# The last two own-projection parts between decode tiles, and the cache gathered in four portions, in a decoder layer on eight cores

## The chip, the cores and the metric

One Trainium2 chip, all 8 of its cores, one launch. Every core runs the same program on its own data. The metric is the device time in microseconds of the slowest core, as the median of several runs of one program; lower is better.

## What is computed

One step of a decoder layer, in float32, for a prompt of 1024 tokens and for 8 sequences that each add one token to a past of 8192. Core c takes 128 prompt tokens (with a halo of 2, and 16 columns ahead of it for the pooling) and decode sequence c. Cut to what matters here:

```
h = rms_norm(x, g_mix);  u_pool, c_q, c_kv, k_pe = split(h @ w_in)     # 512, 384, 256, 32 columns
pool_out = pool_mix(u_pool)              # trailing means over 2/4/8/16 positions, minus the token, a linear map
q = rms_norm(rope(rms_norm(c_q) @ w_uq)) # 8 heads of 64 + 32
ckv, kpe = rms_norm(c_kv), rope(k_pe)
decode:  for each page of the past (page_table): k = rms_norm([ckv @ w_uk, kpe]); s = q . k; softmax; ctx += p @ ckv
prompt:  causal attention over the same kinds of keys
x = x + [rms_norm(pool_out), rms_norm(attn)] @ w_o
x = x + (silu(causal_dwconv(h2 @ w_gate)) * (h2 @ w_up)) @ w_down      # d_ff 2816
```

The first 7 x 128 columns of `w_in` (3 parts for `c_q`, 4 for `u_pool`) make the "own projection". The past of a sequence is 64 tiles of 128 tokens, scattered over pages.

## The kernel before

The work is ordered by hand: each engine has its own list of instructions, and engines meet only at semaphores (`s["name"]`, waited for with `wait_ge`). An engine works its list strictly in order, so what stands behind a waiting instruction waits too.

**Start (TensorE, L596 to L626).** Sums of x squared; own parts 0 to 2 (c_q), half of part 3; the sums for the norm of c_q (L607); the rest of part 3, part 4; then the query matmuls L619 (3 groups of heads, 24 products of 131 columns in all); three quarters of part 5; L624, the sums of squares of the decode token's query; the rest of part 5, and part 6. A part is 8 matmuls (L592), written to a PSUM bank of its own (parts 5 and 6 share bank 6), and `keep_own` on VectorE (L1268) takes it to SBUF. A float32 matmul shows as two records in the trace.

**The decode query.** ScalarE copies the query groups out of PSUM (L1016), squares the decode column of all heads (L1019) and makes a first guess of the root (L998, L999); `newton_rsqrt` (L149, on VectorE, called `root`) refines it; VectorE builds `q_dec` and `q_pe` (`dec_ready`). TensorE multiplies it into the latent space (L700, 16 matmuls of 2 columns); ScalarE and VectorE split the result into a high and a low part (L1062, L1328), the last 4 columns of `wk_hi` and `wk_lo` in each half, and `q_dec_set` opens the decode loop.

**The decode loop (L705).** For each tile t of 128 tokens of the past: `turn(t + 2)` transposes the tile's latents (L663 to L665; L663, the rotary keys, for every fourth tile), ScalarE and VectorE make a high and a low part of it (`c_high` L1042, `c_low` L1309), `keys(t)` multiplies them by the key weights (L673, 12 matmuls), ScalarE squares (`key_squares`) and VectorE sums (`key_sums`). Tiles 0 to 2 are turned ahead of the loop. Three query sums (L633) stand behind keys(6), keys(10) and keys(14) (`Q_SUMS_AT`), the new token's latents behind keys(22) and keys(26).

**The cache.** The tiles lie in `cache`, 8 blocks of 8 tiles, 128 rows of 9216 bytes each. POOL gathers one block by one indirect DMA (L458), on its own queue. Block 0 is issued when `w_uq` and `q_rope` have landed (`uq_in`), blocks 1 to 7 one behind the other when the last own weights have landed. `GATHER_LOAD` says which blocks share a semaphore: block 0 alone, 1 and 2, 3 and 4, 5 to 7. `turn` of a block's first tile waits for its semaphore (L654). Behind the gathers POOL has the squares of the queries (`q_sq`, L464), the pooling sums (L468 to L474), the scaling of `w_lat` (L477), the queries' root (L481 to L487, `q_ready`) and the pooling differences.

**SP's queue** issues the plain DMAs in order: x, constants, own weights 0 to 3 (512 KB each), `w_uq` (1536 KB) and `q_rope`, own weights 4, `w_uk`, `w_ukT`, `ident` (1088 KB together), own weights 5 and 6; then it waits for gather 0 (L381) and issues `w_lat` and seven constants (3.0 MB together); then it waits for `q_ready` and issues the first `x_nat` and `xT` blocks (four of 512 KB).

**Memory.** `w_own` holds the 7 parts at `late_at` by column order, the region in which the decode loop's tiles (`c_hi`, `c_lo`, `wk_hi`, `wk_lo`, `sq_d`) lie later. `hT`, which every own part reads, shares its place with `q_sq`.

Behind the decode loop come the prompt's latents, the decode softmax, the prompt's keys, values and attention, the output projection and the gated MLP with its streamed weights.

Of the kernel before, what the change touches and what calls it, by code (L numbers as in the profile page):

```python
# [26 lines left out]
P = 128  # L27
D = 1024
DC = D // P
# [133 lines left out]
def build(nc, io, stack):  # L163
# [113 lines left out]
    w_own = o.place("w_own", [P, OC, DC * P])  # L277
# [30 lines left out]
        x_squared x_summed own_guessed h_ready own_done own_kept cq_squared cq_summed cq_normed  # L308
# [14 lines left out]
    own_in = [sem(f"own_in{n}") for n in range(OC)]  # L323
# [18 lines left out]
    own_out = lambda n: bank(n + 1)[:, own_cols(n)] if n < OC - 2 else bank(OC - 1)[:, (n - OC + 2) * UW:(n - OC + 3) * UW]  # L342
# [13 lines left out]
    def _(sp):  # L356
# [4 lines left out]
        def own_weights(n):  # L361
            c = OWN_ORDER[n]
            if n == 0:

                half = DC * P // 2
                sp.dma_start(w_own[:, c, 0:half], io["w_own"][c][:, 0:half]).then_inc(s["first_in"], 16)
                sp.dma_start(w_own[:, c, half:], io["w_own"][c][:, half:]).then_inc(own_in[n], 16)
            else:
                sp.dma_start(w_own[:, c, :], io["w_own"][c]).then_inc(own_in[n], 16)

        for n in range(QC + 1):
# [66 lines left out]
    def _(pool):  # L438
# [12 lines left out]

        pool.wait_ge(s["index_set"], 1)
        pool.wait_ge(s["uq_in"], 32)
        for c in range(CHUNKS):
            if c == 1:
                pool.wait_ge(own_in[OC - 1], 16)
            at = bass.IndirectOffsetOnAxis(ap=index[:, c:c + 1], axis=0)
            nc.gpsimd.indirect_dma_start(cache[:, c, :], None, io["cache"], at).then_inc(slot_in[GATHER_LOAD[c]], 16)  # L458
# [1230 lines left out]
```

## Time and profile before

| | us |
|---|---|
| median of 3 runs | 410.92 |
| lowest and highest of them | 409.88, 421.98 |
| the profiled execution, as timed | 413.42 |
| its span (slowest core, 7) | 411.5 |
| spans of the 8 cores | 401.3 to 411.5 |
| TensorE busy in that span | 390.1 (95%) |
| VectorE, ScalarE, GpSimd busy | 242.9, 164.6, 101.1 |

The profiled execution's own time is 1.9 us more than its span, which runs from the first to the last instruction of core 7. All times inside it count from that core's first instruction; another core's from its own. PE is TensorE, DVE is VectorE, ACT is ScalarE, POOL is GpSimd, and SPq is SP's queue of DMA issues. A name such as L673 is line 673 of the kernel before.

### The profile page before, as it was taken

Reading aid. Unit: us, or ns where it says so; the run is one execution under the profiler, and the core shown is the slowest. Engines: PE = TensorE matmul, PEld = TensorE weight load, DVE = VectorE, ACT = ScalarE, POOL = GpSimd, SP = SyncE. Lnnn points to the kernel's source line nnn. Section 1 sums busy time; section 2 is a strip of 40 time slices with the busy share of each in tenths; the row PEclk is TensorE's granted clock in tenths of the full one; section 3 lists DMA queues with packets and bytes.
Section 4 is the critical chain, followed back from the end, with each engine's and each line's share of the span. In section 5 each row is a group of like instructions: output and inputs, shape, how many; then the busy total and the mean of one; then the engine's idle time right before and its main releaser. Section 6 shows DMA issues by size and latency. Waiting matters only on the chain.

```text
span 411.5 us, 8361 instructions; the slowest of 8 cores (401.3 to 411.5 us)
## 1 busy us (share of the span) xinstructions
PE 390.1 (95%) x3250; PEld 365.2 (89%) x3250; DVE 242.9 (59%) x612; ACT 164.6 (40%) x449; POOL 101.1 (25%) x123
## 2 busy tenths in 40 slices
PE   5785899999999999999999898999999999999996
PEld 5785799999999999999698465599999999999996
DVE  2411485665777676699977146626588888882000
ACT  3101357646877776585348354442211111110000
POOL 2006710293141123275612123312011011110000
PEclk9969599999999999999999999999999999999999
DMA  7988995008123200630000009969889887668910
GB/s 189 337 282 266 328 331 184 2 0 211 36 87 107 83 2 0 189 121 1 21 0 2 0 4 288 321 222 312 293 279 294 275 302 249 189 210 247 312 36 19
DMA packets 15129, 68.19 MB, mean 166 GB/s; under 512 B 2017, under 2 KB 3793, under 8 KB 10993
## 3 DMA queue, kind: packets, MB, share of 16 engines
q1 hardware_dynamic: 13762, 58.01, 44.7%
q0 software_dynamic: 1328, 9.65, 7.0%
q8 instruction: 26, 0.43, 0.4%
q14 instruction: 13, 0.11, 0.1%
HBM read 66.87 MB, written 0.78 MB: 164 GB/s over the span
## 4 chain that ended last, share of the span: by engine, by line
PE 84%; issue 7%; DMA 3%; POOL 2%; SPq 1%; DVE 1%; ACT 1%; POOLq 0%; DVEq 0%
PE banks L673 23%; PE banks L952 10%; PE banks L986 10%; PE banks L960 10%; PE banks L872 4%; DMA w_own<-in_w_own 3%; PE banks L817 3%; PE banks L741 2%; PE banks L742 2%; PE banks L831 2%; PE banks L745 2%; PE banks L664 2%; PE banks L772 2%; PE banks L665 2%; POOL probs L547 2%
## 5 line engine op out<-in xcount | busy, mean ns | idle before, releaser
L673 PE MATMUL banks<-wk_hi,c_hi 128*128 128x260 f32 x260 | 58.6, 307 | 0.5 <-DVE q_rot L1330 0.5
L673 PE MATMUL banks<-wk_hi,c_lo 128*128 128x260 f32 x260 | 53.0, 286 | 0.0
L673 PE MATMUL banks<-wk_lo,c_hi 128*128 128x260 f32 x260 | 52.8, 285 | 0.0
L1334 DVE TENSOR_REDUCE d_ss<-sq_d 128x8 f32<-128x512 f32 x65 | 44.4, 682 | 4.2 <-ACT sq_d L1072 1.8
L952 PE MATMUL banks<-h2T,ring 128*128 128x131 f32 x352 | 43.4, 275 | 0.4 <-DVE x1T L1519 0.4
L960 PE MATMUL banks<-h2T,ring 128*128 128x129 f32 x352 | 42.9, 275 | 0.0
L1318 DVE TENSOR_TENSOR c_lo<-banks,c_hi 128x256 fp32r<-128x256 f32 x65 | 27.3, 421 | 24.9 <-ACT c_hi L1051 24.8
L952 PEld LDWEIGHTS banks<-h2T,ring 128*128 128x128 f32 x352 | 41.4, 190 | 0.6 <-DVE x1T L1519 0.6
L673 PEld LDWEIGHTS banks<-wk_hi,c_hi 128*128 128x128 f32 x260 | 40.3, 192 | 1.0 <-DVE q_rot L1330 0.9
L960 PEld LDWEIGHTS banks<-h2T,ring 128*128 128x128 f32 x352 | 41.0, 191 | 0.0
L673 PEld LDWEIGHTS banks<-wk_lo,c_hi 128*128 128x128 f32 x260 | 40.8, 192 | 0.0
L673 PEld LDWEIGHTS banks<-wk_hi,c_lo 128*128 128x128 f32 x260 | 40.5, 190 | 0.0
L1072 ACT ACTIVATE sq_d<-banks 128x512 f32<-128x512 f32 x65 | 38.9, 599 | 1.9 <-PE banks L673 1.9
L986 PE MATMUL banks<-gT,ring 128*128 128x129 f32 x352 | 39.5, 274 | 0.0
L986 PEld LDWEIGHTS banks<-gT,ring 128*128 128x128 f32 x352 | 39.4, 191 | 0.0
L1051 ACT ACTIVATE c_hi<-banks 128x256 fp32r<-128x256 f32 x65 | 24.8, 384 | 25.3 <-PE banks L665 25.2
L1241 ACT ACTIVATE sig<-acc 128x129 f32<-128x129 f32 x22 | 6.9, 312 | 62.7 <-DVE acc L1542 62.7
L573 POOL TENSOR_TENSOR normed<-acc,ffn_root 128x129 f32<-128x129 f32 x22 | 9.1, 412 | 73.2 <-DVE acc L1542 73.2
L516 POOL TENSOR_TENSOR x_lo<-xT,x_hi 128x1024 fp32r<-128x1024 f32 x8 | 19.7, 2478 | 21.0 <-ACT x_hi L1091 21.0
L1561 DVE TENSOR_TENSOR x1T<-x1T,banks 128x129 f32<-128x129 f32 x8 | 2.3, 290 | 34.4 <-PE banks L986 34.4
L1548 DVE RECIPROCAL sig<-sig 128x129 f32<-128x129 f32 x22 | 21.1, 958 | 0.0
L592 PE MATMUL banks<-hT,w_own 128*128 128x147 f32 (+1 forms) x112 | 17.4, 319 | 3.6 <-DMA w_own<-in_w_own 3.6
(329 smaller groups left out, 767.7 us busy)
## 6 DMA issues: line engine op xcount, KB each, us to landing
ring<-in_w_gu SPq DMA_DIRECT2D x22, 1024.0 KB, 6.8
ring<-in_w_down SPq DMA_DIRECT2D x16, 704.0 KB, 5.5
x_nat<-in_x_nat SPq DMA_DIRECT2D x8, 512.0 KB, 3.4
xT<-in_xT SPq DMA_DIRECT2D x8, 512.0 KB, 4.4
w_o<-in_w_o SPq DMA_DIRECT2D x7, 512.0 KB, 9.2
w_own<-in_w_own SPq DMA_DIRECT2D x6, 512.0 KB, 12.0
w_uq<-in_w_uq SPq DMA_DIRECT2D x1, 1536.0 KB, 12.8
w_lat<-in_w_lat SPq DMA_DIRECT2D x1, 1152.0 KB
```

The costliest lines, as they stand in the source:

```text
L516: nc.gpsimd.tensor_tensor(x_lo[i % X_BUFS][:], xT[i % X_BUFS][:], x_hi[:, i % 2].bitcast(F32), ALU.subtract).then_inc(s["x_lo_set"], 1)
L592: last = nc.tensor.matmul(own_out(n), w_own[:, OWN_ORDER[n], k * P:(k + 1) * P], hT[:, k, own_cols(n)], start=(k == 0), stop=(k == DC - 1))
L673: last = nc.tensor.matmul(keys_of(t)[:, a, 0:SCORED], x[:, t % 3, ck, :], w[:, ck, a, :], start=(n == 0), stop=(n == len(terms) - 1))
L872: last = nc.tensor.matmul(bank(O_BANK[d % O_BANKS])[:, 0:T], w_out(d)[:, k * P:(k + 1) * P], mixT[:, k, :], start=(k == 0), stop=(k == DC ...
L952: last = nc.tensor.matmul(bank(GATE_BANK(f))[:, 0:T], w[:, 0, k, :], h2T[:, k, :], start=(k == 0), stop=(k == DC - 1))
L960: last = nc.tensor.matmul(bank(UP_BANK(f))[:, 0:YW], w[:, 1, k, :], h2T[:, k, HALO:T], start=(k == 0), stop=(k == DC - 1))
L986: last = nc.tensor.matmul(bank(6 + d % 2)[:, 0:YW], ring[:, n % RING, j * P:(j + 1) * P], gT[:, f, :], start=(f == 0), stop=(f == FC - 1))
L1051: run(c_hi[:, t % 3], bank(t % 2)[:, 0:2 * P].rearrange("p (c n) -> p c n", c=2), copy).then_inc(s["hi_done"], 1)
L1072: run(sq_d[:, t % 2, :].rearrange("p (a n) -> p a n", a=2), keys_of(t)[:, :, 0:SCORED - NH // 2], square).then_inc(s["squared"], 1)
L1318: tt(c_lo[:, t % 3], bank(t % 2)[:, 0:2 * P].rearrange("p (c n) -> p c n", c=2), c_hi[:, t % 3].bitcast(F32), ALU.subtract)\
L1334: vec.tensor_reduce(d_ss[:, t, :], sq_d[:, t % 2, :].rearrange("p (h d) -> p h d", d=DN), AX.X, ALU.add).then_inc(s["summed"], 1)
L1548: step(vec.reciprocal(z, z))
```

## The change

Five things are done in one. (1) Own weights 4 are loaded ahead of `w_uq`; `ident`, `w_ukT`, `w_uk` follow `q_rope`, and the own weights 5 and 6 come last, into the place of the cache's last block. (2) The decode column's squares are taken from PSUM, group by group, ahead of the copy, and L624 stands straight behind the query matmuls. (3) Own parts 5 and 6 leave the start and stand behind keys(1) and keys(2), in bank 7; `keep_own` for them stands at t = 4 of VectorE's loop, and what reads the result or overwrites `hT` (POOL's `q_sq` and sums) waits for it. (4) The gathers: block 0 as before; block 1 behind the last own weights; block 2 ahead of the scaling of `w_lat`, blocks 3 and 4 behind it; blocks 5 to 7 behind `q_ready`. Blocks 1 and 2 have a semaphore each. The query sums move from tiles 6, 10, 14 to 8, 12, 16, and VectorE's two rotations of the queries from t = 5, 6 to 7, 8. (5) `newton_rsqrt` has four operations instead of five, and no self-wait behind the first.

```diff
-EARLY_POOL = 2
-GATHER_LOAD = (0, 1, 1, 2, 2, 3, 3, 3)
-Q_SUMS_AT, NEW_AT, TOKENS_AT, HALO_AT, ROTARY_AT = 6, 22, 34, 44, 38
+EARLY = QC + 2
+GATHER_LOAD = (0, 1, 2, 3, 3, 4, 4, 4)
+Q_SUMS_AT, NEW_AT, TOKENS_AT, HALO_AT, ROTARY_AT = 8, 22, 34, 44, 38
...
-    step(eng.tensor_scalar(out, sums, 1.0 / n, EPS, ALU.mult, ALU.add))
-    step(eng.tensor_tensor(tmp, guess, guess, ALU.mult))
+    eng.tensor_scalar(out, sums, 1.0 / n, EPS, ALU.mult, ALU.add)
+    step(eng.scalar_tensor_tensor(out=tmp, in0=guess, scalar=-0.5, in1=guess, op0=ALU.mult, op1=ALU.mult))
     step(eng.tensor_tensor(tmp, tmp, out, ALU.mult))
-    step(eng.tensor_scalar(tmp, tmp, -0.5, 1.5, ALU.mult, ALU.add))
-    return eng.tensor_tensor(out, tmp, guess, ALU.mult)
+    return eng.scalar_tensor_tensor(out=out, in0=tmp, scalar=1.5, in1=guess, op0=ALU.add, op1=ALU.mult)
...
-    w_own = o.place("w_own", [P, OC, DC * P])
+    w_own = o.place("w_own", [P, EARLY, DC * P])
+    w_own_late = Area(nc, wide_at + 4 * (CHUNKS - 1) * PER * LAT, wide_end).place("w_own_late", [P, OC - EARLY, DC * P])
+    own_weight = lambda n: w_own[:, n, :] if n < EARLY else w_own_late[:, n - EARLY, :]
...
-        for n in range(QC + 1):
+        for n in range(EARLY):
             own_weights(n)
         for dst, name in ((w_uq[:], "w_uq"), (q_rope[DN:P], "q_rope")):
             sp.dma_start(dst, io[name]).then_inc(s["uq_in"], 16)
-        own_weights(QC + 1)
-        for dst, name in ((w_uk[:], "w_uk"), (w_ukT[:], "w_ukT"), (ident[:], "ident")):
+        for dst, name in ((ident[:], "ident"), (w_ukT[:], "w_ukT"), (w_uk[:], "w_uk")):
             sp.dma_start(dst, io[name]).then_inc(s["uk_in"], 16)
-        for n in range(QC + 2, OC):
+        for n in range(EARLY, OC):
             own_weights(n)
...
+        def gather(chunks):
+            for c in chunks:
+                at = bass.IndirectOffsetOnAxis(ap=index[:, c:c + 1], axis=0)
+                nc.gpsimd.indirect_dma_start(cache[:, c, :], None, io["cache"], at).then_inc(slot_in[GATHER_LOAD[c]], 16)
         pool.wait_ge(s["index_set"], 1)
         pool.wait_ge(s["uq_in"], 32)
-        for c in range(CHUNKS):
-            if c == 1:
-                pool.wait_ge(own_in[OC - 1], 16)
...
+        gather(range(1))
+        pool.wait_ge(own_in[EARLY], 16 * (OC - EARLY))
+        gather(range(1, 2))
-        pool.wait_ge(s["q_kept"], len(GROUPS) + 1)
+        pool.wait_ge(s["q_kept"], len(GROUPS))
         pool.wait_ge(s["q_swapped"], len(GROUPS))
-        pool.wait_ge(s["own_done"], OC)
+        pool.wait_ge(s["own_kept"], OC)
         pool.wait_ge(s["dec_ready"], 1)
...
         pool.wait_ge(s["lat_w_in"], 16)
+        gather(range(2, 3))
         nc.gpsimd.tensor_tensor(w_lat[:], w_lat[:], many("g_mix").unsqueeze(2).to_broadcast([P, DC, LAT]), ALU.mult)\
             .then_inc(s["w_lat_scaled"], 1)
+        gather(range(3, 5))
...
         nc.gpsimd.tensor_tensor(qT[0:DH], q_raw[:], q_root[:], ALU.mult).then_inc(s["q_ready"], 1)
+        gather(range(5, CHUNKS))
...
-        own_part(5, range(3 * DC // 4))
-        pe.wait_ge(s["q_kept"], len(GROUPS) + 1)
+        pe.wait_ge(s["own_squared"], 1 + len(GROUPS))
         nc.tensor.matmul(bank(7)[0:DH, 0:NH], ones[0:DH, 0:DH], dec_sq[:], start=True, stop=True).then_inc(s["dec_done"], 1)
-        own_part(5, range(3 * DC // 4, DC))
-        own_part(6)
...
-        pe.wait_ge(s["own_kept"], OC)
+        pe.wait_ge(s["own_kept"], EARLY)
         turn(2)
...
             keys(t)
+            if t in (1, 2):
+                own_part(EARLY + t - 1)
...
-        for g in range(len(GROUPS)):
+        for g, (h0, n) in enumerate(GROUPS):
             act.wait_ge(s["q_done"], g + 1)
+            run(dec_sq[:, h0:h0 + n], by_head(bank(Q_BANK[g])[0:DH], g)[:, :, DEC], square).then_inc(s["own_squared"], 1)
             run(group_heads(q_raw, g), by_head(bank(Q_BANK[g])[0:DH], g), copy).then_inc(s["q_kept"], 1)
-        act.wait_ge(s["q_kept"], len(GROUPS))
-        run(dec_sq[:], q_raw[:, :, DEC], square).then_inc(s["q_kept"], 1)
...
+            if t == 4:
+                dve.wait_ge(s["own_done"], OC)
+                for n in range(EARLY, OC):
+                    keep_own(n)
             if t >= 3:
                 key_sums(t - 3)
-            if t == 5:
+            if t == 7:
...
-            if t == 6:
+            if t == 8:
```

## Rows read from the trace of the kernel before

**Rows 1.** The page's first line, and a core of the view of the cores.

```profile
span 411.5 us, 8361 instructions; the slowest of 8 cores (401.3 to 411.5 us)
...
core 0: 403.8 us, clock 0.990
```

**Rows 2.** TensorE's waits, core 7, 100 us to the end: total, times, longest.

```profile
PE banks L883 <- POOL probs L547: 2.0, 3, 0.9
...
PE banks L952 <- DVE x1T L1519: 0.4, 1, 0.4
```

**Rows 3.** Timeline of TensorE, core 7: start, length, line, idle time before it.

```profile
17.26 1.16 PE L592 MATMUL banks<-hT,w_own 128*128 128x147 f32 x8
21.77 4.29 PE L592 MATMUL banks<-hT,w_own 128*128 128x147 f32 x16 [3.34 <-DMA w_own<-in_w_own]
...
32.02 1.66 PE L592 MATMUL banks<-hT,w_own 128*128 128x147 f32 x12
33.51 0.26 PE L624 MATMUL banks<-dec_sq,ones 96*96 96x8 f32 x2
33.63 2.75 PE L592 MATMUL banks<-hT,w_own 128*128 128x147 f32 x20
...
42.57 3.57 PE L700 MATMUL banks<-q_dec,w_ukT 128*128 128x2 f32 x16 [5.65 <-DVE q_pe L1302]
...
47.18 0.80 PE L673 MATMUL banks<-wk_hi,c_hi 128*128 128x260 f32 x2 [0.51 <-DVE q_rot L1330]
...
52.43 0.27 PE L663 MATMUL banks<-ident,cache 128*128 128x128 f32 x1
...
59.39 0.27 PE L663 MATMUL banks<-ident,cache 128*128 128x128 f32 x1
```

**Rows 4.** Timeline of TensorE, core 0.

```profile
36.46 1.84 PE L700 MATMUL banks<-q_dec,w_ukT 128*128 128x2 f32 x16
...
42.33 0.27 PE L663 MATMUL banks<-ident,cache 128*128 128x128 f32 x1
...
51.60 0.30 PE L663 MATMUL banks<-ident,cache 128*128 128x128 f32 x1 [2.13 <-issue]
```

**Rows 5.** Timeline of ScalarE, cores 7 (two rows), 0 and 6.

```profile
32.21 0.39 ACT L1016 ACTIVATE q_raw<-banks 96x262 f32<-96x262 f32 x1 [0.85 <-PE banks L619]
...
40.25 0.26 ACT L998 ACTIVATE dec_guess<-banks,eps 96x8 f32<-96x8 f32 x1 [7.40 <-remote]
...
33.51 0.26 ACT L998 ACTIVATE dec_guess<-banks,eps 96x8 f32<-96x8 f32 x1 [0.96 <-PE banks L624]
...
42.74 0.28 ACT L1050 ACTIVATE r_hi<-banks 128x128 fp32r<-128x128 f32 x1 [9.73 <-remote]
```

**Rows 6.** Timeline of SP's queue and POOL, core 7; last row: POOL, core 0.

```profile
30.71 0.33 SPq L382 DMA_DIRECT2D w_lat<-in_w_lat  x1
...
19.95 1.26 POOL L458 DMA_INDIRECT cache<-in_cache,index  x1 [17.09 <-DMA q_rope<-in_q_rope]
30.75 0.97 POOL L458 DMA_INDIRECT cache<-in_cache,index  x1 [9.54 <-DMA w_own<-in_w_own]
...
43.28 2.29 POOL L464 TENSOR_TENSOR q_sq<-q_raw 96x1048 f32<-96x1048 f32 x1 [4.32 <-remote]
...
49.44 4.03 POOL L477 TENSOR_TENSOR w_lat<-w_lat,cols 128x2304 f32<-128x2304 f32 x1
...
89.09 2.44 POOL L487 TENSOR_TENSOR qT<-q_raw,q_root 96x1048 f32<-96x1048 f32 x1
...
31.61 0.97 POOL L458 DMA_INDIRECT cache<-in_cache,index  x1 [9.64 <-DMA w_own<-in_w_own]
```

**Rows 7.** Windows, cores 7 and 0: busy by engine; last: granted clock, DMA share, GB/s.

```profile
20.00:30.00 10.00, 8.23 (x47) 8.24 (x48) 1.78 (x6) 0.50 (x1) 1.21 (x1) 0.66 0.90 310
...
45.00:50.00 5.00, 4.49 (x21) 4.09 (x21) 1.16 (x4) 1.21 (x5) 4.61 (x8) 0.50 0.98 328
...
50.00:55.00 5.00, 3.40 (x25) 3.07 (x26) 4.77 (x7) 1.64 (x6) 1.41 (x1) 1.00 1.01 319
```

More of the change, by code:

```diff
@@ L307, in build @@
         ones_set index_set
-        x_squared x_summed own_guessed h_ready own_done own_kept cq_squared cq_summed cq_normed
+        x_squared x_summed own_guessed h_ready own_done own_kept own_squared cq_summed cq_normed
         q_done q_kept q_swapped dec_done dec_ready q_squared q_summed q_guessed q_ready q_spun halo_q
@@ L322, in build @@
     s = {n: sem(n) for n in names}
-    own_in = [sem(f"own_in{n}") for n in range(OC)]
+    own_in = [sem(f"own_in{n}") for n in range(EARLY + 1)]
     slot_in = [sem(f"slot_in{n}") for n in range(max(GATHER_LOAD) + 1)]
@@ L365, in own_weights @@
                 half = DC * P // 2
-                sp.dma_start(w_own[:, c, 0:half], io["w_own"][c][:, 0:half]).then_inc(s["first_in"], 16)
-                sp.dma_start(w_own[:, c, half:], io["w_own"][c][:, half:]).then_inc(own_in[n], 16)
-            else:
-                sp.dma_start(w_own[:, c, :], io["w_own"][c]).then_inc(own_in[n], 16)
-        for n in range(QC + 1):
+                sp.dma_start(own_weight(n)[:, 0:half], io["w_own"][c][:, 0:half]).then_inc(s["first_in"], 16)
+                sp.dma_start(own_weight(n)[:, half:], io["w_own"][c][:, half:]).then_inc(own_in[n], 16)
+            else:
+                sp.dma_start(own_weight(n), io["w_own"][c]).then_inc(own_in[min(n, EARLY)], 16)
+        for n in range(EARLY):
             own_weights(n)
@@ L468, in _ @@
         nc.gpsimd.tensor_copy(usT[:, :, 0:HIST], many("state_pool").rearrange("p (g r) -> p g r", g=NG))
-        pool.wait_ge(s["own_kept"], OC)
         step(nc.gpsimd.tensor_copy(usT[:, :, HIST], uT[:, :, PRE + DEC]))
@@ L591, in own_part @@
                     pe.wait_ge(s["h_ready"], k + 1)
-                last = nc.tensor.matmul(own_out(n), w_own[:, OWN_ORDER[n], k * P:(k + 1) * P], hT[:, k, own_cols(n)], start=(k == 0), stop=(k == DC - 1))
+                last = nc.tensor.matmul(own_out(n), own_weight(n)[:, k * P:(k + 1) * P], hT[:, k, own_cols(n)], start=(k == 0), stop=(k == DC - 1))
             if chunks[-1] == DC - 1:
@@ L603, in _ @@
         own_part(3, range(DC // 2))
-        pe.wait_ge(s["cq_squared"], 1)
+        pe.wait_ge(s["own_squared"], 1)
         pe.wait_ge(s["h_ready"], DC + 1)
@@ L1009, in _ @@
         act.wait_ge(s["own_kept"], QC)
-        run(sq_cq[:], cq[:], square).then_inc(s["cq_squared"], 1)
+        run(sq_cq[:], cq[:], square).then_inc(s["own_squared"], 1)
         act.wait_ge(s["cq_summed"], 1)
         guess(cq_stat[0][:], bank(0)[:, UW:UW + T], RQ).then_inc(s["own_guessed"], 1)
-        for g in range(len(GROUPS)):
+        for g, (h0, n) in enumerate(GROUPS):
             act.wait_ge(s["q_done"], g + 1)
+            run(dec_sq[:, h0:h0 + n], by_head(bank(Q_BANK[g])[0:DH], g)[:, :, DEC], square).then_inc(s["own_squared"], 1)
             run(group_heads(q_raw, g), by_head(bank(Q_BANK[g])[0:DH], g), copy).then_inc(s["q_kept"], 1)
-        act.wait_ge(s["q_kept"], len(GROUPS))
-        run(dec_sq[:], q_raw[:, :, DEC], square).then_inc(s["q_kept"], 1)
         act.wait_ge(s["dec_done"], 1)
@@ L1283, in _ @@
         last.then_inc(s["cq_normed"], 1)
-        for n in range(QC, QC + EARLY_POOL):
+        for n in range(QC, EARLY):
             dve.wait_ge(s["own_done"], n + 1)
@@ L1305, in _ @@
         tt(wk_lo[:, :, :, cols_w], by_half(w_uk[:]), wk_hi[:, :, :, cols_w].bitcast(F32), ALU.subtract)
-        for n in range(QC + 2, OC):
-            dve.wait_ge(s["own_done"], OC)
-            keep_own(n)
         def c_low(t):
```

6 lines of the change are left out of this document (2 added, 4 removed).

## The prediction

> **What bounds the kernel now.** The view of the cores comes first. The unit of time is the slowest core, and the cores run the same program over spans of 401.3 to 411.5 us [rows 1], so 10 us separate the best core from the one that is timed. The waits of TensorE after 100 us come next: four groups, 3.8 us in all, of which the longest and the shortest stand here [rows 2], and the six cores that I compared show the same four. So from 100 us on a core only runs off its TensorE work, and what decides its span is when it gets there. I use one mark for that: the start of the transposes of decode tile 8 (the second transpose L663 after the decode loop has begun). On core 7 it stands at 59.39 us for a span of 411.5 us [rows 3]: 352.1 us remain. On core 0 it stands at 51.60 us for 403.8 us [rows 1, 4]: 352.2 us remain. A microsecond at that mark is a microsecond of the result, on the slowest core.
>
> Then TensorE's own timeline up to the mark, on core 7 [rows 3]. It idles 3.34 us before 21.77 us, waiting for the weights of own part 4; it runs at half clock after that, its granted clock being 0.66 on average over 20 to 30 us [rows 7]; the query matmuls L619 end at 32.0 us; own parts 5 and 6 run up to 36.2 us; then it idles 5.65 us before L700 at 42.57 us, and keys(0) starts at 47.18 us. Core 0 does the same from L700 at 36.46 us [rows 4], 6.1 us earlier. Those 6 us are no computation. ScalarE's L998 needs a matmul of 0.26 us that stands at 33.51 us on core 7, and starts at 40.25 us, "remote"; on core 0 the same wait is 0.96 us; on core 6 another ScalarE instruction that waits for TensorE is held 9.73 us [rows 3, 5]. These holds fall into 33 to 43 us, where seven gathers are issued one behind the other from 30.75 us and SP starts its next stream at 30.71 us [rows 6]. I call them the late signals. On core 0 a smaller loss takes their place: tile 8's transposes wait 2.13 us, because block 1 shares its semaphore with block 2 [rows 4].
>
> **The change part by part**, on core 7, in the profiled execution's time (413.42 us around a span of 411.5).
>
> *Weights of part 4 ahead of w_uq.* Both have landed when the same bytes have landed, so the later one still comes at 21.77 us, but now it is w_uq. Part 4 (8 matmuls) runs behind part 3b, which ends near 18.4 us [rows 3]. Its price: the ten matmuls from 33.63 us are followed by other work 2.58 us later, 0.258 us each at full clock, so 2.06 us; TensorE is through at 20.5 us and idles 1.3 us instead of 3.34. An idle of 2.13 us on core 0 left the clock at 1.00, where 3.34 us on core 7 did not [rows 3, 4, 7]. I take full clock. The 24 query matmuls have 131 columns against 147: 24 x 0.230 = 5.5 us, from 21.8 to 27.3 us. Before, they ended at 32.0 us. This step alone gains 4.7 us at that place; were the clock down for the first 3 us of them, 1.5 us of it is lost.
>
> *Squares taken from PSUM by group; L624 straight behind the queries.* The last square (under 0.39 us, the row of the larger copy), L624 (0.26 us), the copy and 2.95 us from L998 to L700 as on core 0 give dec_ready at 27.3 + 0.4 + 0.3 + 0.4 + 2.9 = 31.3 us at the latest [rows 3 to 5].
>
> *Gather 0 becomes the wait.* It is issued when w_uq is in: 19.95 us now, 21.8 us then. It lands 30.71 - 19.95 = 10.76 us later; SP, which waits for it, goes on at 30.71 us [rows 6]. Today that is hidden behind own parts 5 and 6, at 36.2 us. With them gone TensorE has only turn(0) to do, and that needs gather 0. From both sides: if all bytes ahead of it are the same, it lands at 30.7 us as now; if the issue shifts it whole, at 32.5 us. I take 32.5, since nearly all of the 10.76 us passes with few bytes of SP left. The cover of parts 5 and 6 is therefore gone, and the wait is about 4.7 us (27.8 to 32.5).
>
> *The clock behind that wait.* The idle of 5.65 us on core 7 is followed by a granted clock of 0.50 over 45 to 50 us [rows 7]. At that clock, L700 to the transposes of tile 4 take 52.43 - 42.57 = 9.86 us; at full clock on core 0, 42.33 - 36.46 = 5.87 us [rows 3, 4]. I take the slow one: 4.7 us is nearer to the two idles that lost the clock than to the one that kept it. Before L700 stand five transposes, 1.1 us at half clock (0.22 each, twice the pace of the full-clock ones).
>
> *Own parts 5 and 6 in the loop.* Behind keys(1) and keys(2): 2 x 2.06 = 4.1 us, all on the path (before, they lay ahead of the late signals). With the clock still down at the first, up to 2 us more. TensorE queues nothing behind a wait there: the weights are in by 30.75 us [rows 6].
>
> Sum: 32.5 + 1.1 + 9.86 + 2.06 = 45.5 us at tile 4; + 6.96 (52.43 to 59.39) + 2.06 = 54.5 us at the mark, against 59.39: 4.9 us less.
>
> *VectorE.* keep_own of parts 5 and 6 moves behind c_low(4); 0.5 us on an engine with the two 2.06 us gaps to catch up in. q_spun goes two tiles later, with q_squared. Nothing waits. *The shorter root* (one operation and one self-wait fewer): about 0.2 us per call, but TensorE's waits after 100 us that end at VectorE are 0.4 us in all [rows 2]. I count 0.2 us in total, at most 0.5. Time: 413.4 - 4.9 - 0.2 = 408.3 us.
>
> *Gathers in portions, and what POOL now does ahead of them.* Behind POOL's wait on own_kept stand the gathers, SP's x_nat stream (through q_ready) and the pooling sums. Block 1 is issued near 31 us and needed at 54.5. Block 2: own_kept is complete near 49.5 us; the way from L464 to L477 took 49.44 - 43.28 = 6.16 us; issue at 55.7, landing 10.8 us later 66.5; needed at tile 16, two stretches of 7.7 us behind the mark (the loop's four tiles with one query sum): 69.9. Spare 3.4 us. Blocks 3, 4 have 10 us to spare. Blocks 5 to 7: q_ready was 91.5 us (L487's end), 32.1 us behind the mark; two tiles later 35.6 us: issue from 90.1 us. On core 0 two gathers issued from 31.61 us landed at 51.60, 20.0 us for 2.36 MB beside 3.1 MB of SP [rows 4, 6]; three (3.54 MB) beside 2.1 MB of x_nat and xT are 5.6 MB, 20.7 us: 110.8. Needed at tile 40, 59.5 us behind the mark: 114.0. Spare 3.2 us. So no wait in the forecast, but two of them are near.
>
> A rule speaks against this part. The Trainium skill, SBUF — State Buffer, "Who interferes with whom", says that GpSimd is shut out for the whole of a VectorE instruction that holds their shared ports, and cannot write DMA descriptors meanwhile. No row here shows a gather issued wholly beside the loop; by the rule, portions 2 to 4 come later than those of the trace. That is rival C.
>
> **The rivals.**
> B, slower than before: *the late signals come back behind the new wait.* In their favour: they began some 3 us after SP's stream started, on four of eight cores, and that stream now starts at 32.5 us, so they would hit 35.5 to 45 us, where L700's result and the first tiles pass between TensorE and ScalarE. Against: only one gather is issued beside the stream instead of seven, and under 10 to 30 us, with as many bytes moving, no such hold exists. The price on a core is the hold of rows 5, 6.4 us (7.40 less the ordinary 0.96) to 9.7 us; it decides from 5.1 us, the forecast's gain. With 7 us: 415.3 us.
> C: *a portion lands late.* Every microsecond past the 3.4 or 3.2 us of slack counts once. If landing took a third longer (14.4 us, 27.6 us): 0.2 and 3.7 us, 412.2 us.
> D: *the first wait is shorter and the clock stays up.* Gather 0 at 30.7 us and full clock: 30.7 + 0.55 + 5.87 + 2.06 + 9.02 = 48.2 us, 11.2 us gained, 402.2 us; only one of the two holds gives 404.3 to 406.5.
> E: *the start moves and nothing comes of it*, since block 1 now waits. Against: it has 10 us of slack.
>
> **How the numbers follow.** The profiled execution was 413.42 us, the median of the runs 410.92: how long the late signals hold differs from run to run. What replaces them does not, so I don't take off the whole 2.5 us, but half: 407.0 us. Chances: forecast (404.5 to 410) 0.52, B (410.5 to 417) 0.20, C (409 to 413) 0.10, D (400.5 to 404.5) 0.16, E 0.02. Holding 8 in 10: 403.0 to 413.5. A difference of 2% (8.2 us) is about what a measurement of this kernel can tell from no change: faster than 402.7 us takes nearly all of D's two holds, 0.07; slower than 419.1 us takes B with more than the longest hold seen, 0.03; within, 0.90.
>
> **What would show it.** The queries L619 start near 21.8 us at full clock and end near 27.3. turn(0) waits for the gather near 32 us on every core, not on some. keys(0) near 38 us on all cores, the cores' spans within 3 us of each other, and the mark near 54.5. ScalarE's waits on TensorE of 1 us instead of 7. Cores 0 to 3 get slower, not faster: their mark was 51.6 us or less. Wrong if tile 16 or tile 40 waits for its block (C), if a "remote" wait of over 3 us stands after 33 us (B), or if the clock stays at 1.00 through 30 to 40 us (D).

## The result and the profile after

The changed kernel is slower: 426.43 us median of six runs (419.62 to 467.35) against 410.79 us of the kernel before beside it. In four of these six runs, as in many of every kernel here, some cores (a die of four or a half of one) were granted a lower clock and took longer; runs and cores without that are called undisturbed, and over the undisturbed runs the ratio is 1.0253, with a 95% interval of 1.0213 to 1.0293, some 10 us. The forecast was 407.0 us, the range ended at 413.5.

The profiled execution took 420.85 us. Its view of the cores, which do the same work and yet differ by almost 11 us:

```profile
core 2: 408.3 us, clock 0.987
...
core 5: 419.0 us, clock 0.971
...
core 7: 408.8 us, clock 0.983
```

No core is below 408.3 us; before, the best had 401.3 [rows 1]. Line numbers in a view are those of the kernel that ran, so they shift by a few from run to run. TensorE's timeline on the slowest core, 5; it answers to rows 3.

```profile
21.02 5.63 PE L625 MATMUL banks<-cqn,w_uq 128*128 128x131 f32 x48 [0.47 <-issue]
26.90 0.33 PE L629 MATMUL banks<-dec_sq,ones 96*96 96x8 f32 x2 [0.26 <-ACT dec_sq L1021]
30.86 0.45 PE L666 MATMUL banks<-ident,cache 128*128 128x128 f32 x1 [3.63 <-DMA cache<-in_cache,index]
...
43.38 0.27 PE L666 MATMUL banks<-ident,cache 128*128 128x128 f32 x1
...
52.33 0.27 PE L666 MATMUL banks<-ident,cache 128*128 128x128 f32 x1
...
61.80 0.45 PE L667 MATMUL banks<-ident,cache 128*128 128x128 f32 x1 [3.35 <-DVE c_lo L1319]
...
124.63 0.45 PE L666 MATMUL banks<-ident,cache 128*128 128x128 f32 x1 [5.92 <-issue]
```

Up to the mark it is the forecast, a little better: queries at 21 us, the wait for gather 0, the mark at 52.33 us. On the eight cores the mark lies at 50.3 to 53.1 us. Then come two waits that the forecast does not have. The one before the transposes of tile 11 (61.80 us, for `c_lo` on VectorE) stands on all eight cores, 3.34 to 3.36 us long. The one at tile 40 (124.63 us) stands on cores 0, 3, 5 and 6 only, 3.7 to 5.9 us long; the profile names no releaser for it ("issue"), but L666 of tile 40 stands behind the wait for blocks 5 to 7, and it goes when they are gathered early (run two below). Windows of TensorE (busy us, granted clock, DMA share, GB/s) show what each leaves behind; the first four are of core 5, the last is of core 2:

```profile
32.00:42.00 10.00, 9.92 (x52) 0.58 0.94 301
52.00:60.00 8.00, 6.45 (x52) 1.00 0.23 75
60.00:70.00 10.00, 8.20 (x47) 0.66 0.73 236
...
124.00:130.00 6.00, 5.37 (x28) 0.57 0.22 60
...
60.00:70.00 10.00, 8.60 (x67) 1.00 0.68 238
```

On core 5 the granted clock is near its lower level (1.2 GHz, 0.50) for a part of the time behind each of the three idles (3.63, 3.35 and 5.92 us). The stretch from tile 8 to tile 16, which takes 15.6 us where nothing waits (core 5 of run three below), takes 21.5 us on core 5: 3.35 us of wait and 2.5 us of clock. On core 2 the same idle of 3.35 us left the clock at 1.00, and the stretch took 19.2 us.

Now the cause of the first wait, in the timelines of VectorE and of GpSimd (POOL), core 5:

```profile
52.72 1.69 DVE L1380 TENSOR_TENSOR q_raw<-q_raw,q_rope 32x1048 f32<-32x1048 f32 x1
...
55.69 5.50 DVE L1383 TENSOR_TENSOR q_raw<-q_raw,q_rotated 32x1048 f32<-32x1048 f32 x1
61.23 0.42 DVE L1319 TENSOR_TENSOR c_lo<-banks,c_hi 128x256 fp32r<-128x256 f32 x1
...
53.39 1.35 POOL L477 TENSOR_TENSOR sum<-sum 128x131 f32<-128x131 f32 x1
55.01 1.01 POOL L456 DMA_INDIRECT cache<-in_cache,index  x1 [0.27 <-POOL sum L477]
56.04 4.04 POOL L481 TENSOR_TENSOR w_lat<-w_lat,cols 128x2304 f32<-128x2304 f32 x1
60.24 1.81 POOL L456 DMA_INDIRECT cache<-in_cache,index  x1 [0.16 <-issue]
...
94.62 1.02 POOL L456 DMA_INDIRECT cache<-in_cache,index  x1 [0.16 <-issue]
```

The second rotation of the queries, L1383, takes 5.50 us; on core 7 of the kernel before the same instruction took 1.24. It ends at 61.19 us, 1.11 us behind the end of the scaling of `w_lat` at 60.08; on the other seven cores it takes 5.51 us. c_low(9), for which TensorE's tile 11 waits, stands behind it on VectorE. The gather behind the scaling, issued while the rotation ran on to 61.19 us, took 1.81 us. The last row answers to the forecast's 90.1 us for the issue of blocks 5 to 7.

The kernel before had this meeting already, on cores of which the prediction read TensorE, ScalarE and the gathers, but not these rows. Its VectorE and GpSimd, core 0:

```profile
48.60 3.92 DVE L1378 TENSOR_TENSOR q_raw<-q_raw,q_rotated 32x1048 f32<-32x1048 f32 x1
...
46.50 4.92 POOL L477 TENSOR_TENSOR w_lat<-w_lat,cols 128x2304 f32<-128x2304 f32 x1
```

48.60 + 3.92 = 52.52 us, again 1.1 us behind the end of the scaling (51.42). Cores 1 and 2 had it too (3.92 us, and 4.97 us at L1375; TensorE then waited 1.09 and 2.29 us for `c_lo`), core 7 not: its mark was so late that the scaling, at 49.44 us [rows 6], was over when the rotations came, at 56.23 and 58.56 us.

### The profile page after: what moved, and what is told of

It reads as the page before. It is cut to its first block, busy times and chain, and to the rows that moved or that the text cites. A ratio compares the mean times of both kernels' runs of the same rounds, so it can differ in the third digit from the quotient of the medians.

```text
span 419.0 us, 8348 instructions; the slowest of 8 cores (408.3 to 419.0 us)
## 1 busy us (share of the span) xinstructions
PE 393.1 (94%) x3250; PEld 367.1 (88%) x3250; DVE 240.4 (57%) x597; ACT 165.3 (39%) x451; POOL 102.5 (24%) x123
## 4 chain that ended last, share of the span: by engine, by line
PE 81%; issue 7%; DMA 5%; POOL 2%; SPq 2%; ACT 1%; DVE 1%; POOLq 0%; DVEq 0%; ACTq 0%
PE banks L676 23%; PE banks L957 10%; PE banks L991 9%; PE banks L965 9%; PE banks L877 4%; DMA q_rope<-in_q_rope 3%; PE banks L822 3%; PE banks L746 2%; DMA cache<-in_cache,index 2%; PE banks L667 2%; PE banks L747 2%; PE banks L836 2%; PE banks L750 2%; PE banks L668 2%; PE banks L777 2%
## 5 line engine op out<-in xcount | busy, mean ns | idle before, releaser
L676 PE MATMUL banks<-wk_hi,c_hi 128*128 128x260 f32 x260 | 60.5, 316 | 0.2
L676 PE MATMUL banks<-wk_lo,c_hi 128*128 128x260 f32 x260 | 54.5, 293 | 0.0
L676 PE MATMUL banks<-wk_hi,c_lo 128*128 128x260 f32 x260 | 54.3, 291 | 0.0
L676 PEld LDWEIGHTS banks<-wk_hi,c_hi 128*128 128x128 f32 x260 | 42.0, 200 | 0.9 <-DVE q_rot L1331 0.5
L676 PEld LDWEIGHTS banks<-wk_lo,c_hi 128*128 128x128 f32 x260 | 42.4, 199 | 0.0
L676 PEld LDWEIGHTS banks<-wk_hi,c_lo 128*128 128x128 f32 x260 | 42.1, 198 | 0.0
L522 POOL TENSOR_TENSOR x_lo<-xT,x_hi 128x1024 fp32r<-128x1024 f32 x8 | 19.7, 2461 | 20.9 <-ACT x_hi L1094 20.9
L667 PE MATMUL banks<-ident,cache 128*128 128x128 f32 x64 | 19.5, 305 | 3.3 <-DVE c_lo L1319 3.3
```

The source lines that it names most:

```text
L522: nc.gpsimd.tensor_tensor(x_lo[i % X_BUFS][:], xT[i % X_BUFS][:], x_hi[:, i % 2].bitcast(F32), ALU.subtract).then_inc(s["x_lo_set"], 1)
L667: nc.tensor.transpose(out[:, 0:P], src[:, 0:P], ident[:])
L676: last = nc.tensor.matmul(keys_of(t)[:, a, 0:SCORED], x[:, t % 3, ck, :], w[:, ck, a, :], start=(n == 0), stop=(n == len(terms) - 1))
```

## The experiments

The theory: P, the rotation is held by the scaling; L, blocks 5 to 7 are late because they are issued at `q_ready` beside SP's stream of x. The rivals stand in the expectations. "Kernel three" and the like is the kernel of run three.

**One: the scaling behind the rotation.**

```diff
         gather(range(2, 3))
+        pool.wait_ge(s["q_spun"], 2)
         nc.gpsimd.tensor_tensor(w_lat[:], w_lat[:], ...
```

> GpSimd's scaling of w_lat waits until VectorE's second rotation of the queries is done; nothing else differs from the changed kernel. Theory P (the rotation, 5.50 us instead of 1.24, is held by the scaling, 4.04 us, on the port that the two engines share): the rotation falls to 1.2 to 1.7 us on every core, the wait of 3.35 us for c_lo at tile 11 is gone, the granted clock over 60 to 70 us is 1.00 instead of 0.66, and the cores without a wait at tile 40 end near 403 us instead of 408 to 410. The cores that wait at tile 40 still do, since q_ready and tile 40 both come earlier; the slowest core is at 411 to 414, the time 3 to 6 us under the changed kernel's. Rival Q (the gather issued beside it at 55.0 us, or its landing data, holds the rotation): it stays above 4 us and nothing moves.

Measured: 414.24 and 414.90 us in its undisturbed runs. VectorE and GpSimd on core 3, and TensorE's window on core 5:

```profile
55.51 1.24 DVE L1384 TENSOR_TENSOR q_raw<-q_raw,q_rotated 32x1048 f32<-32x1048 f32 x1
...
54.83 1.01 POOL L456 DMA_INDIRECT cache<-in_cache,index  x1 [0.27 <-POOL sum L477]
56.84 4.03 POOL L482 TENSOR_TENSOR w_lat<-w_lat,cols 128x2304 f32<-128x2304 f32 x1 [1.00 <-DVE q_raw L1384]
61.01 0.97 POOL L456 DMA_INDIRECT cache<-in_cache,index  x1
...
60.00:70.00 10.00, 9.86 (x78) 1.00 0.71 230
```

The rotation is back at 1.24 us although the gather is issued beside it (54.83 to 55.84 us), so it was not the gather: rival Q falls. And the gather behind the scaling, with no rotation beside it, takes 0.97 us to issue instead of 1.81. The wait at tile 11 is gone on all cores and the clock is 1.00 where it was 0.66. Cores 0, 4 and 6, which here have no wait at tile 40, end at 403.3 to 404.3 us; the others, with waits of 2.8 to 4.7 us there, at 407.3 to 412.8 (core 2 without that one, but with a later one of 1.1 us). P is shown, with its price: from the mark to the end 352.7 to 353.0 us on those three cores, against 358.5 on cores 1, 4 and 7 of the changed kernel and 356.4 on its core 2.

**Two: blocks 5 to 7 right behind blocks 3 and 4**, with the scaling where the change has it; **three: both edits.**

```diff
-        gather(range(3, 5))
+        gather(range(3, CHUNKS))
...
-        gather(range(5, CHUNKS))
```

> Blocks 5 to 7 are gathered right behind blocks 3 and 4 (issue near 62 to 66 us instead of 94.6), with the rest as in the changed kernel. Theory L (they are issued too late, and land beside SP's x_nat and xT, 27.4 us after issue on core 5): no core waits at tile 40, the cores 0, 3, 5 and 6 lose their 3.7 to 5.9 us there and the half clock behind it, every core ends between 408 and 411 us, time about 411. The wait at tile 11 stays. Rival M (five gathers in a row crowd out block 3, or bring the late signals back): a wait at tile 24 or a wait on TensorE of over 3 us on ScalarE between 62 and 85 us, and a slowest core of 414 us or more.

> Both edits together: the scaling of w_lat behind the second rotation, and blocks 5 to 7 right behind blocks 3 and 4. Theories P and L: neither the wait at tile 11 nor that at tile 40, mark at 50.3 to 53 us as in the changed kernel and 352 us behind it as in the kernel before: spans of 402.5 to 405.5 us on all eight cores, time 405.5 to 408. That would also be the forecast of 407.0 with its two missed steps mended. If something else was lost between the mark and 100 us, the spans stay above 407.

Measured: two, 412.99 and 413.49 us, every undisturbed core between 406.5 and 411.8, no wait at tile 40, the wait at tile 11 still there, 2 us above the 411 that was expected. Three, 409.45 us in its one undisturbed run, beside 409.37 in the one of the kernel before; undisturbed cores 404.1 to 408.6 us, neither wait. L is shown as far as it says that an earlier issue cures it, and rival M falls. But three was to be 405.5 to 408 and is level with the kernel before: with both mishaps mended, no gain can be seen, in one run beside one. Late signals are back too, now beside the longer row of gathers from 60 us; ScalarE on core 0:

```profile
67.22 0.38 ACT L1054 ACTIVATE c_hi<-banks 128x256 fp32r<-128x256 f32 x1 [3.24 <-remote]
```

Cores 0 and 1 take 9.4 and 9.7 us from tile 16 to 20, where cores 4 to 7 take 7.7, and have 355.0 and 355.3 us behind the mark, where those have 353.0 to 353.4.

**Four: is it SP's stream that makes blocks 5 to 7 late?** Edit one, and SP waits for them before it issues x_nat and xT.

```diff
         sp.wait_ge(s["q_ready"], 1)
+        sp.wait_ge(*gathered(5))
```

> The kernel with the scaling behind the rotation, blocks 5 to 7 behind q_ready as in the changed kernel, and SP's x_nat and xT held back until those blocks have landed. Theory N (the blocks are late because x_nat and xT share the DMA engines with them): they land 11 to 14 us after the first issue instead of 19 to 27, and no core waits at tile 40. Rival O (POOL's descriptors or the memory's side set the pace): 18 us or more, and some cores still wait at tile 40. The streams of x, 11 us or more later, may make ScalarE or TensorE wait behind 115 us; that is not part of the question.

Measured, from the first issue to SP's first x_nat: 14.5, 15.0, 15.5 and 14.8 us on cores 0, 2, 5 and 6, but 21.8, 20.5, 21.3 and 21.5 us on cores 1, 3, 4 and 7. GpSimd and SP's queue on core 0:

```profile
87.28 1.02 POOL L457 DMA_INDIRECT cache<-in_cache,index  x1 [0.15 <-issue]
...
101.78 0.33 SPq L398 DMA_DIRECT2D x_nat<-in_x_nat  x1
```

So the core's own stream is part of it (29.9 us on core 5 of the changed kernel, 94.62 to about 124.5), and something outside the core another part: half of the cores need 21 us with no stream of their own. Neither N nor O stands alone.

The record says which half. Take the cores in twos, 0 and 1, 2 and 3, 4 and 5, 6 and 7. In each two, the core that issues these blocks later, by its own clock, is the one that waits for them longer. The view of the DMAs in the changed kernel, cores 0 (issue at 94.97 us) and 1 (93.79 us); the last number is the median from issue to landing of the three:

```profile
cache<-in_cache,index POOLq DMA_INDIRECT x3, 21.5
...
cache<-in_cache,index POOLq DMA_INDIRECT x3, 14.4
```

It is so in all four twos of the changed kernel (14.4 to 15.7 us for the earlier core, 20.5 to 21.8 for the later), of run one (14.9 to 16.1 and 16.9 to 21.2), of this run (9.0 to 9.9 and 11.1 to 12.9) and of run five (14.6 to 15.3 and 18.7 to 20.8). The waits at tile 40 fall on the later core of each two, cores 0, 3, 5 and 6 in the changed kernel and 1, 3, 5 and 7 in run one. That the two share something in this transfer is the reading; no run moved one core's gathers alone, and what they share is open. The x blocks, 14 to 21 us later, made TensorE wait 8 to 11 us between tiles 36 and 40, for ScalarE, which squares x_nat there: that stream can't simply go last.

**Five: does the port change hands between instructions?** The changed kernel with the scaling in four.

```diff
-        nc.gpsimd.tensor_tensor(w_lat[:], w_lat[:], ...
+        for h in range(4):
+            k = slice(h * DC // 4, (h + 1) * DC // 4)
+            last = nc.gpsimd.tensor_tensor(w_lat[:, k], w_lat[:, k], ...
```

> The changed kernel with the scaling of w_lat as four instructions of 576 columns in place of one of 2304, back to back. Theory T (the port changes hands at the ends of instructions): the second rotation is held by about one quarter (1.0 us) and takes 2.2 to 3.3 us instead of 5.50, the wait at tile 11 falls from 3.35 us to under 1. Rival S (VectorE is held for as long as GpSimd has work on the port): the rotation stays at 5 us or more and the wait at 3 us.

Measured, VectorE and GpSimd on core 5:

```profile
54.29 5.92 DVE L1385 TENSOR_TENSOR q_raw<-q_raw,q_rotated 32x1048 f32<-32x1048 f32 x1
...
54.65 4.45 POOL L483 TENSOR_TENSOR w_lat<-w_lat,cols 128x576 f32<-128x576 f32 x4
```

T falls and S holds, on all eight cores (5.92 or 5.93 us). The four take 4.45 us, and the rotation ends 1.11 us behind the last of them: VectorE got no turn in between.

**Six: the crowd of gathers, put back into the changed kernel** (blocks 1 to 6 in one row, block 7 at `q_ready`; blocks 2 and 3 now share a semaphore, and so do 4 to 6).

```diff
-        gather(range(1, 2))
+        gather(range(1, 7))
...
-        gather(range(2, 3))
...
-        gather(range(3, 5))
...
-        gather(range(5, CHUNKS))
+        gather(range(7, CHUNKS))
```

> Blocks 1 to 6 are all issued where the changed kernel issues block 1 (near 28 to 38 us), block 7 where it issues blocks 5 to 7. Theory F (the late signals of the kernel before come from the crowd of gathers beside SP's stream): on some cores a wait on TensorE of 5 us or more, 'remote', returns on ScalarE or VectorE between 33 and 45 us, and the mark goes from 50.3 to 53.1 us back to 56 us or later there. Rival G (they came from something else that the change moved): no such wait, marks as in the changed kernel within 1 us. Under both, the wait of 3.35 us at tile 11 stays where the rotation still meets the scaling, and that at tile 40 goes down to what one block costs.

Measured: 413.93 us. Only core 7 has a wait of the kind in question (ScalarE, 3.97 us for L701, where the ordinary wait at half clock is 2.73; it costs TensorE 1.33 us); the marks are 50.7 to 52.3 us on six cores and 54.4 and 54.5 on cores 6 and 7. The 5 us that F asks for came nowhere, so F in this form falls; G's 1 us doesn't hold on two cores, of which core 6 got gather 0 late, at 32.6 us. The rotation took 4.26 us here.

**Seven: staging alone, in the kernel before.** Own parts, weights and rotations as they were; blocks 2 to 7 behind the scaling.

```diff
+        gather(range(1))
+        pool.wait_ge(own_in[OC - 1], 16)
+        gather(range(1, 2))
...
             .then_inc(s["w_lat_scaled"], 1)
+        gather(range(2, CHUNKS))
```

> The kernel before with one part of the change alone: blocks 2 to 7 are gathered behind the scaling of w_lat instead of in one row behind block 1 (block 2 shares a semaphore with 3, blocks 4 to 7 share one). Theory F: no core is held more than 2 us by a wait on TensorE in 33 to 45 us, the marks of the slow cores (55 to 59.4 us on cores 4 to 7) come down to 51 to 53, and cores 0 to 3 lose the wait for block 2 at tile 8. All spans 401 to 406, time 404 to 407: then staging the gathers is the whole gain of the change and moving the own parts adds none. Rival G: cores still differ by 8 us or more, slowest near 410, time as before. Where a mark comes early, the second rotation may meet the scaling as on cores 0 to 2 of the kernel before (3.92 to 4.97 us).

> The same kernel as before with blocks 2 to 7 gathered behind the scaling. If staging is the whole gain of the change: ratio to before 0.986 to 0.994 again, 404.5 to 406.5 us.

Measured on two chips: ratios to before of 0.9901 (0.9863 to 0.9939) and 0.9895 (0.9853 to 0.9937), 404.74 to 406.92 us in undisturbed runs. Its view of the cores, and TensorE on core 7 at the places of rows 3:

```profile
core 0: 400.1 us, clock 0.996
...
core 7: 404.7 us, clock 0.991
```

```profile
32.42 0.26 PE L628 MATMUL banks<-dec_sq,ones 96*96 96x8 f32 x2
32.54 2.75 PE L596 MATMUL banks<-hT,w_own 128*128 128x147 f32 x20
35.12 0.27 PE L667 MATMUL banks<-ident,cache 128*128 128x128 f32 x1
...
35.67 1.84 PE L704 MATMUL banks<-q_dec,w_ukT 128*128 128x2 f32 x16
```

No hold of 7 us; own parts 5 and 6 fill the time to gather 0, L704 runs at full clock (1.84 us; 3.57 in rows 3), and the marks are 48.1 to 50.2 us on all cores, 2 to 3 us earlier than in the changed kernel. Rotations and scaling meet on no core (1.24 to 1.73 us for a rotation); on core 7 the scaling ends at 45.95 us, ahead of both. What is left of late signals is smaller and later: TensorE waits 1.6 and 2.0 us on cores 5 and 7 at 56 us, while the row of gathers is in flight. It is the first kernel here that is faster than the kernel before, by 1.0%, with both intervals clear of 1.

**Eight: the late weights behind gather 0.** Kernel three, with SP's DMAs of own parts 5 and 6 behind `sp.wait_ge(*gathered(0))`.

> The kernel with both edits, and SP's DMAs of own parts 5 and 6 moved behind its wait on gather 0, ahead of w_lat. Theory H (gather 0 is late because it shares its 8.6 us with 1.0 MB of late weights ahead of it): it lands 2 to 3 us earlier, 27.5 to 28.7 us instead of 30.1 to 31.4, TensorE waits about 1 us instead of 2.3 to 4.2, keeps full clock through 30 to 40 us on most cores (0.50 to 0.66 now), keys(0) comes 4 to 6 us earlier, the mark at 46.5 to 49 us, spans 399 to 403, time about 404. Rival K (what counts is issue and descriptors, not the bytes beside it): gather 0 lands within 0.5 us of where it does now, nothing gained; and the late weights, 3 us later, may make own part 5 wait.

Measured: ratio to before 0.9976 (0.9954 to 0.9998). TensorE waits 1.0 to 2.5 us for gather 0, which lands at 28.5 to 30.5 us, so H is right in kind and about half in size. From turn(0) to tile 4 the cores take 10.3 to 12.7 us, where 6.4 us at full clock (run nine) and 2.1 of an own part would be 8.5: the clock is still lost, on core 4 too (0.83 over 29.0 to 39.2 us), whose idle was only 0.97 us. Marks are 48.6 to 51.8 us, spans 401.7 to 407.5.

**Nine: own parts 5 and 6 back ahead of the loop**, in kernel three: `own_part(5)` and `own_part(6)` behind the sum for the decode query, into bank 6, kept on VectorE before c_low(0), and not behind keys(1) and keys(2).

```diff
         nc.tensor.matmul(bank(7)[0:DH, 0:NH], ones[0:DH, 0:DH], dec_sq[:], ...
+        for n in range(EARLY, OC):
+            own_part(n)
...
-            if t in (1, 2):
-                own_part(EARLY + t - 1)
```

> The kernel with both edits (scaling behind the rotation, blocks 5 to 7 behind 3 and 4) with own parts 5 and 6 put back ahead of the loop, straight behind the sum for the decode query; weights in the cache's last block and the order of the weights as in the changed kernel. Theory W (moving the two parts into the loop is itself a loss: their 4.1 us no longer lie beside gather 0, and the clock falls in the wait that they covered): TensorE waits about 1.5 us for their weights (28.2 us), turn(0) starts at 32 to 33 us with gather 0 landed, at full clock; keys as in the kernel with staging alone from there (15.0 us from turn(0) to the mark): mark 47 to 48.5 us, spans 399 to 402 on all cores, time 402 to 404.5, against 409.5 with the parts in the loop and 404.7 to 406.6 with staging alone. Rival X (the place of the parts doesn't matter, since they cost TensorE the same 4.1 us anywhere): mark 50.3 to 52.5 us and 408 to 409 us.

> The same kernel as the one with both edits and own parts 5 and 6 ahead of the loop, beside the kernel with staging alone on the same chip. Its marks were 46.2 to 49.3 us there, against 48.1 to 50.2 with staging alone. Theory W2 (a mark is worth its microseconds): spans 399.5 to 402.5 on a chip at full clock, time 402 to 405, 1 to 2 us under staging alone. Rival Y (the order of the weights and the later rotation give nothing on the slowest core, since that is the one with a late signal at 64 us): the two within 1 us of each other.

Measured first in a group of runs in which nearly every core was granted a mean clock of 0.92 to 0.95, with the kernel before at 428.85 us: 0.9938 (0.9915 to 0.9961). Then on another chip beside staging alone, at full clock: 0.9894 (0.9860 to 0.9928), 405.26 to 406.09 us. W is right about the mark: 45.6 to 49.9 us, mean 47.6, against a mean of 51.6 on the undisturbed cores of kernel three. So taking the two parts into the loop costs 4.0 us at the mark (the two were measured on different chips). That is nearly their own 4.1 us, but they are not free outside the loop: turn(0) starts at 34.1 us on average with them, 30.7 us without. Behind it, 13.6 us to the mark instead of 20.9: 4.1 for the parts that stand elsewhere, and some 3.2 of clock. TensorE on core 0 of kernel three over 30 to 43 us, and of this kernel over 34.8 to 48:

```profile
30.00:43.00 13.00, 12.61 (x74) 0.67 0.76 247
...
34.80:48.00 13.20, 12.87 (x111) 1.00 0.99 291
```

So only 0.7 us of the two parts lies hidden beside gather 0, and most of the 4.0 us is the clock. On core 0 it was 0.72 over 30.7 to 36.4 us, behind a wait of 2.1 us for the late weights, and at 1.00 again from turn(0) on: the parts take the slow stretch, and not the first tiles. W2 falls and Y holds: the mean mark is 1.1 us before that of staging alone beside it (48.8 on its six undisturbed cores; 49.3 on the other chip), and the slowest core is no better. What it lost again is a late signal; ScalarE on core 7:

```profile
64.66 0.38 ACT L1054 ACTIVATE c_hi<-banks 128x256 fp32r<-128x256 f32 x1 [2.94 <-remote]
```

Cores 4 to 7 take 9.0 to 9.4 us from tile 16 to 20, cores 0 to 3 take 7.7.

**Ten: the crowd with the parts ahead**, the scaling where the change has it, in the low-clock group of run nine.

> The changed kernel with blocks 1 to 6 issued in one row (as in the run with the crowd) and own parts 5 and 6 ahead of the loop. That crowd gave one wait of 4 us on one core with the parts in the loop. Theory F2 (the late signals need the crowd, and where they fall is a matter of what TensorE, ScalarE and VectorE pass to each other in those microseconds): waits on TensorE of 5 us or more, 'remote', on two or more cores between 33 and 45 us, with marks spread by 6 us or more over the cores as in the kernel before. Rival G2 (the order of the weights or their place in SBUF removed them): no such wait, marks within 3 us of each other, near 48 us.

Measured: ratio to before 0.9984 (0.9953 to 1.0016), beside 0.9938 for kernel nine. The marks spread from 46.7 to 52.6 us, as F2 says, but by waits of TensorE of 1.5 to 2.9 us before keys(0) on five cores and slow hand-overs behind them; the longest "remote" wait is 3.50 us. Between F2 and G2, nearer to F2.

**Eleven: one gather in flight.** Kernel nine, block 4 issued when 3 has landed, 5 when 4 has, 6 and 7 at `q_ready`.

> As g1, but GpSimd waits for block 3 to land before it issues block 4, and for 4 before 5; blocks 6 and 7 come behind q_ready. Theory F3 (a late signal needs several gathers in flight): no wait of ScalarE or VectorE on TensorE, or of TensorE on ScalarE, of 0.8 us or more beyond the ordinary between 50 and 85 us; the stretch from tile 16 to tile 20 is 7.7 us on all cores instead of 9.0 to 9.4 on four; spans 399 to 401.5 us, time about 402. Tile 40 has block 5 long since, tile 48 needs block 6 at about 124 us. Rival Z (one gather beside the loop is enough, or the place decides): waits of 1 us or more stay on some cores, or blocks 6 and 7 land late beside x_nat and TensorE waits at tile 48.

Measured: 0.9895 (0.9858 to 0.9932), 404.86 to 406.95 us. From tile 16 to 20 all eight cores take 7.7 us, and no wait of TensorE over 0.6 us is left between 50 and 90 us: F3's forecast came true for this place. The run spaces out the issues on GpSimd as well as the transfers, so which of the two the late signals need is not told; on cores 5 and 7 of run nine the waits ended 1.7 and 1.8 us behind the last issue of the row. But between tiles 40 and 44 TensorE now waits 0.7 to 1.7 us for ScalarE on five cores (near 110 to 114 us), beside gathers 6 and 7 and the stream of x. The gain is given back there, and the ratio is that of kernel nine; that it is x_nat again that ScalarE waits for is argued from run four, not shown.

## Why the prediction was wrong

*The start.* Right. w_uq in at 21 us and the queries over at 26.7 (27.3 forecast); gather 0 the wait, on all cores, landing 8.9 us behind its issue where 10.8 was taken; half clock behind it (0.58 over 32 to 42 us); the own parts 2 us each on the path; the mark at 52.33 us, 54.5 forecast. No late signal over 5 us came back: rival B did not happen. D half happened: gather 0 landed 1.6 us earlier than forecast, but the clock did not stay up.

*The step that failed first* is in the paragraph on VectorE: "q_spun goes two tiles later, with q_squared. Nothing waits." (q_spun is the signal of the two rotations.) Two tiles later, on cores whose marks are now all early, the second rotation meets the scaling of `w_lat`. The step looked at dependencies and not at what else is running on the other engine then, and at core 7, the only kind of core on which the two did not meet. It cost 5.5 us of the span on cores 1, 4, 7 and, by the sum below, 5 (358.5 against 353.0 us behind the mark), and 3.4 us on core 2, where the clock stayed up. The forecast cited the Trainium skill's SBUF — State Buffer, "Who interferes with whom", but weighed it only for descriptors. Those are held too, briefly (1.81 us for an issue beside the rotation, 0.97 without), and nothing waited for that. The same section of the Trainium skill says that a VectorE instruction with two SBUF inputs contends with a GpSimd instruction that reads SBUF, and calls the shared ports an exclusive lock; the rotation is just such an instruction. The traces agree: the one that is held ends its own length, less some 0.13 us, behind the other. The rotation (1.24 us alone) ended 1.1 us behind the scaling in 5.50 and in 3.92 us; on core 0 of the kernel before the scaling (4.03 us alone, 4.92 here) ended 3.9 us behind the first rotation.

*The second* is the spare of 3.2 us of blocks 5 to 7, with rival C's size. They were issued at 94.62 us on core 5 instead of 90.1; the loss above lay ahead of q_ready and shifted tile 40 as well. What broke the spare was the landing, 29.9 us on core 5 instead of 20.7; rival C had 27.6. The 20.7 was read off one core; under run four the longer landing goes with being the later of two neighbouring cores, in sixteen cases of sixteen. C also left out the clock: behind its wait of 5.92 us core 5 lost 8.2 us (366.7 less 358.5 behind the mark).

*The sum on core 5*: 352.1 us behind the mark, + 0.9 that stays in kernel three (353.0; its cause was not looked for), + 5.5, + 8.2 = 366.7. With the mark at 52.33 that is the span of 419.0 us. The forecast's span was 406.4: 2.2 us better at the mark, 14.6 worse behind it, and nothing to be seen of the 0.2 for the shorter root. The forecast also takes 1.25 us off for the median, 408.3 to 407.0, while its rivals are priced without that (415.3 is 408.3 + 7); on the forecast's own footing each would be 1.25 us lower.

*Where the expected gain went.* The late signals were the main loss of the slow cores, and staging the gathers takes most of it away by itself, for 1.0%. All else that sets kernel nine apart from staging alone (the order of the weights, the squares from PSUM, the later rotations and scaling, the shorter root) is worth 1.1 to 1.7 us of the mark together; which of them was not tried apart. The own parts in the loop cost 4.0. The forecast had all three in one sum and so hid that one of them is a loss: it said that the cover of parts 5 and 6 was gone, priced the wait, and didn't ask what leaving them in place would give.

*Open*: what two neighbouring cores share when blocks 5 to 7 land; and what makes a signal late. In the kernel before, ScalarE's "remote" waits were 3.1 to 9.7 us on cores 4 to 7. Run seven takes the crowd of gathers out of 33 to 45 us, changes little else, and they are gone; runs six and ten put it back into other arrangements, and no wait is longer than 4 us. So the crowd has a part in it and is not enough, and what else it takes stays open.

## What to carry to other kernels

Before an instruction is moved in time, list what the engine that shares a resource with it runs at the new time, on early and late cores both: a core that already runs as early as the change will make the others shows the meeting in the trace of before. A change of several parts is costed part by part against leaving that part out; here one part was the gain and another ate it. And a wait removed from the slowest core is worth only the distance to the next one, which stood at 56 to 67 us, or at 110 to 114. Work that fills a wait can also be what brings the clock back before the chain goes on: a wait costs its length and the slower work behind it.

## What the runs showed of the hardware

- Four GpSimd instructions in a row, 4.45 us with no semaphore between them, held VectorE to the end of the last (5.92 us for a rotation of 1.24). Between two that do have a wait, the pooling sums L476 and L477, VectorE got its turn: L1380 took 1.69 us and L477 1.35 instead of 0.46.
- The issue of a gather on GpSimd is held as well: 1.80 or 1.81 us on all eight cores of the changed kernel, where it stands beside the end of the rotation, 0.97 us in run one, where it does not. The other way round nothing is lost: a rotation that starts 0.68 us into such an issue takes its 1.24 us.
- The rotation's record starts 0.35 us before the scaling's (55.69 and 56.04 us), with a gather issued just ahead on GpSimd, and yet it is the rotation that waits for all of it. By the Trainium skill, SBUF — State Buffer, "Who interferes with whom", it is the order of issue that decides who blocks; by start times alone this trace differs, and the measurement stands. Why is open.
- On core 5 of the changed kernel, idles of 3.35 and 5.92 us were followed by granted clocks of 0.66 and 0.57 in the windows behind them, 2.2 to 2.5 us more on top of each. Behind the same 3.35 us on core 2 the clock was 1.00; behind 0.97 us on core 4 of run eight it was 0.83. The length of the idle alone doesn't settle it here.
- With a mean clock of 0.92 to 0.95 the kernel of run nine gained 0.6%, at full clock 1.1%; the two intervals overlap (0.9915 to 0.9961, 0.9860 to 0.9928), so that the gain depends on the clock is not shown.
- In sixteen twos of neighbouring cores (0 and 1 to 6 and 7, four runs), the core that issued three gathers later waited longer for them every time, 16.9 to 21.8 us in the median against 14.4 to 16.1 beside the stream of x, and 11.1 to 12.9 against 9.0 to 9.9 without it.
